# Opening of a two-block transformer kernel: modulation and the first two weight tiles, arranged by channel blocks

### What is the reference?

```python
c_act = silu(c)                                     # 1 x 1024
mod = c_act @ ada_w[0] + ada_b[0]                   # 1024 x 9216 matrix
sh1, sc1, g1, sh2, sc2, g2, sh3, sc3, g3 = split(mod, 9)
h = rms_norm(x, norm_g) * (1 + sc1) + sh1           # 256 x 1024
g, u = split(h @ w_in, 2)                           # w_in 1024 x 5632 (22 tiles of 1 MB)
x = x + 0.5 * g1 * ((silu(g) * u) @ w_out)          # w_out 2816 x 1024 (16 tiles of 0.7 MB)
...
```

### What was edited?

The columns of the first eight modulation tiles are regrouped, so that tile k holds the shift and the scale of channel block k (128 channels). Even tiles are summed on VectorE, odd ones on TensorE. As soon as a block's sums are there, the block is scaled (VectorE), shifted (ScalarE, once as the high part and once in full), and its low part made (GpSimd in place of VectorE); TensorE adds the block's products into both of the first two weight tiles (`open_part`). All large loads are issued by SyncE in one order at the start, with the first two weight tiles among the first two modulation tiles; the small loads move to ScalarE's queue. The next two modulation tiles (8 and 9) are summed after the first two weight tiles and tile 10 after them, where before 8 and 9 fell to the first two slots of the loop and 10 to the fourth. The spreading of the bias begins before the loop over the input tiles and ends in the third pair of output tiles.

```diff
@@ -581,15 +579,8 @@
         @block.sync
         def _(sp):
-            sp.dma_start(table[0:NB, :], a["rel_bias"]).then_inc(small_loaded, 16)
-            sp.dma_start(onehot[:, :], a["onehot"]).then_inc(small_loaded, 16)
-            sp.dma_start(lamp[:, :], a["a_lambda"].partition_broadcast(P).rearrange("q a n -> q (a n)")).then_inc(small_loaded, 16)
-            sp.dma_start(fgate_b[:, :], a["fgate_b"]).then_inc(small_loaded, 16)
-            sp.dma_start(prm[:, :], a["prm"]).then_inc(prm_loaded, 16)
             sp.dma_start(c_row, a["c_row"].partition_broadcast(P).rearrange("q a n -> q (a n)")).then_inc(c_row_loaded, 16)
             sp.dma_start(X[:, :, :], a["xT"]).then_inc(x_loaded, 16)
-
-            sp.wait_ge(mod_eaten, 2)
             def tiles(name, t0=0, n=None, i=None):
...
@@ -610,12 +601,18 @@
                     sp.dma_start(slot(raw, g), src).then_inc(w_loaded[g % RING], 16)
             def ffn(w_in, w_out):
-                tiles(w_in, 0, RING)
+                if w_in != "f00_in":
+                    tiles(w_in, 0, RING)
                 with sp.Fori(0, 3) as i:
                     tiles(w_in, RING, BODY, i)
                 tiles(w_in, 21, 1)
                 tiles(w_out)
+            for k in range(OPEN):
+                sp.dma_start(open_tile[k][:, :], a["ada"][k]).then_inc(open_loaded[k], 16)
+                if k < RAW_TILES:
+                    tiles("f00_in", k, 1)
+            tiles("f00_in", 2, 1)
             ffn("f00_in", "f00_out")
             for kind, t in A_ORDER:
                 tiles(f"a_{kind}{t}")
...
@@ -720,6 +717,10 @@
                     split(LIN[w_out].tile0 + 2 * m + 3)
                     presum(nxt, m - 1)
+            for k in range(DC):
+                pool.wait_ge(hh_ready, SET["n0"] + k + 1)
+                pool.wait_ge(open_shifted, k + 1)
+                nc.gpsimd.tensor_tensor(HL[:, k, :], QT[:, k, :], f32(HH[:, k, :]), ALU.subtract).then_inc(hl_ready, 1)
             pool.sem_inc(hidden_lo, 2)
             hidden(0, "f00_in", "f00_out", 1)
             second_lows("attA", OT)
...
+            def open_direct(k):
+
+                pe.wait_ge(open_loaded[k], 16)
+                w = open_tile[k][:, :].rearrange("p (k n) -> p k n", k=DC)
+                for m in range(2):
+                    for c in range(DC):
+                        last = mm(ps_direct[k][:, m:m + 1], w[:, c, m * P:(m + 1) * P], c_act[:, c:c + 1],
+                                  start=(c == 0), stop=(c == DC - 1))
+                last.then_inc(direct_ready, 1)
+
+            def open_part(t, k):
+
+                ln = LIN["f00_in"]
+                if k == 0:
+                    tile_wait(ln.tile0 + t)
+                    for m in range(2):
+                        freed_wait(ln.chunk0 + 2 * t + m, None)
+                w = wparts(ln.tile0 + t)
+                outs = [ps[:, BANK[ln.chunk0 + 2 * t + m], 0:SEQ] for m in range(2)]
+                if t == 0:
+                    pe.wait_ge(hh_ready, SET["n0"] + k + 1)
+                for m in range(2):
+                    for u in range(2):
+                        mm(outs[m], w[u][:, k, m * P:(m + 1) * P], HH[:, k, :], start=(k == 0 and u == 0), stop=False)
+                if t == 0:
+                    pe.wait_ge(hl_ready, SET["n0"] + k + 1)
+                for m in range(2):
+                    last = mm(outs[m], w[0][:, k, m * P:(m + 1) * P], HL[:, k, :], start=False, stop=(k == DC - 1))
+                    if k == DC - 1:
+                        last.then_inc(units_done, 1)
+
             def ffn(f, w_in, w_out, new, nxt, ada, raw_n=None):
                 ln = LIN[w_in]
                 more = ada is not None
                 raw = raw_n is not None
-                t0 = RAW_TILES if raw else 0
+                t0 = RAW_TILES if raw or f == 0 else 0
                 if raw:
                     raw_tile(w_in, 0, raw_n, mid=lambda: norm_sum(raw_n))
                     raw_tile(w_in, 1, raw_n)
...
+            open_direct(1)
+            open_part(0, 0)
+            open_part(0, 1)
+            open_direct(3)
+            open_part(0, 2)
+            for k in range(3):
+                open_part(1, k)
+            pe.wait_ge(line_ready, 1)
+            open_direct(5)
+            for k in (3, 4):
+                open_part(0, k)
+                open_part(1, k)
+            open_direct(7)
+            for k in range(5, DC):
+                open_part(0, k)
+                open_part(1, k)
+            ffn(0, "f00_in", "f00_out", None, 1, 10)
             differential()
...
@@ -1318,9 +1358,12 @@
             def load_mod(n, i=None):
-                if n >= 10:
-
+                if n >= OPEN + 2:
                     act.wait_ge(mod_eaten, at(i, 4, eaten(n - 2)))
+                elif n == OPEN:
+                    act.wait_ge(open_dots, 1)
+                else:
+                    act.wait_ge(direct_ready, 1)
                 src = a["ada"][n] if i is None else a["ada"][bass.ds(i * 4 + n, 1)].rearrange("a p f -> (a p) f")
                 act.dma_start(mod_ring[:, (n % 2) * TILE:(n % 2 + 1) * TILE], src).then_inc(mod_loaded[n % 2], 16)
...
@@ -1438,6 +1481,16 @@
                         f(silu[:, t % 2, :], TX[:, 2 * t, 0:SEQ], ACT.Silu, bias=TX[:, 2 * t, SEQ:SEQ + 1]).then_inc(freed["a"], 1)
                         act.wait_ge(freed["d"], FREE[q + 1][1])
                         f(GUH[:, t, :], graw[:, t % 2, :], ACT.Copy).then_inc(hidden_hi, 1)
+                elif n == 0:
+                    for t in range(RAW_TILES):
+                        q = ln.chunk0 + 2 * t
+                        act.wait_ge(units_done, CHUNK_UNIT[q])
+                        f(silu[:, t, :], ps[:, BANK[q], 0:SEQ], ACT.Silu).then_inc(freed["a"], 1)
+                        split(ln.tile0 + t + 3)
+                        act.wait_ge(freed["d"], FREE[q + 1][1])
+                        f(GUH[:, t, :], graw[:, t, :], ACT.Copy).then_inc(hidden_hi, 1)
+                        load_mod(ada + t)
+                    bias_part(1)
                 else:
                     split(ln.tile0 + 2)
                 with act.Fori(0, 3) as i:
...
@@ -1446,13 +1499,15 @@
                 for t in range(18 + t0, 22):
                     if t > 18 + t0:
                         slot_(t - 1)
+                    if n == 0:
+                        bias_part(t - 18)
                     if not more:
                         act.wait_ge(mem_loaded, 16)
                         for k in range(4 * (t - 20), 4 * (t - 19)):
                             f(SQ[:, k, :], MEM[:, k, :], ACT.Square).then_inc(squares_ready, 1)
                 slot_(21)
...
@@ -1470,8 +1525,8 @@
                     if more and m and ada + mod0 + m + 1 < ADA_TILES:
                         load_mod(ada + mod0 + m + 1)
                     split(lo.tile0 + 2 * m + 3)
-                    if n == 0 and m < 5:
-                        bias_part(m)
+                    if n == 0 and m == 2:
+                        bias_part(4)
                     if m:
                         if nxt in RSET:
                             raw_high(nxt, m - 1, FREE[lo.chunk0 + m - 1][1])
...
@@ -1609,37 +1664,43 @@
                         output(s - 1)
                 output(s1 - 1)
-            act.wait_ge(prm_loaded, 16)
-
-            for n in (0, 6, 1, 7, 2, 3, 4, 5):
-                if n < 6:
-                    act.dma_start(first_tile(n), a["ada"][n]).then_inc(first_loaded[n], 16)
-                else:
-                    act.dma_start(mod_ring[:, (n % 2) * TILE:(n % 2 + 1) * TILE], a["ada"][n]).then_inc(mod_loaded[n % 2], 16)
+            act.dma_start(prm[:, :], a["prm"]).then_inc(prm_loaded, 16)
+            act.dma_start(onehot[:, :], a["onehot"]).then_inc(small_loaded, 16)
+            act.dma_start(table[0:NB, :], a["rel_bias"]).then_inc(small_loaded, 16)
+            act.dma_start(lamp[:, :], a["a_lambda"].partition_broadcast(P).rearrange("q a n -> q (a n)")).then_inc(small_loaded, 16)
+            act.dma_start(fgate_b[:, :], a["fgate_b"]).then_inc(small_loaded, 16)
             act.wait_ge(vec_consts, 1)
-            f(c_act[:, :], col("c", 0, DC), ACT.Silu).then_inc(c_ready, 1)
+            step(f(act_scratch[:, :], eps[:, :], ACT.Silu))
             act.wait_ge(c_row_loaded, 16)
             f(c_row, c_row, ACT.Silu).then_inc(c_row_ready, 1)
+            act.wait_ge(prm_loaded, 16)
+            f(c_act[:, :], col("c", 0, DC), ACT.Silu).then_inc(c_ready, 1)
             act.wait_ge(x_loaded, 16)
             for k in range(DC):
                 square(0, k)
             act.wait_ge(units_done, 8)
             f(bias_row, ps[0:A_HEADS, OUT_BANKS[0], :], ACT.Copy).then_inc(line_ready, 1)
             act.sem_inc(freed["a"], 6)
-            act.wait_ge(lam_sum_ready, 1)
-            f(lam_exp[:, :], lam_sum[:, :], ACT.Exp).then_inc(lam_exp_ready, 1)
-            norm_root(0)
-            split(0)
-            split(1)
-
-            act.wait_ge(direct_ready, 1)
```

(134 more changed lines are left out.)

### What did one profiled run look like?

How to read it: one execution, slowest core, us unless ns; L and a number is a source line. 1 busy time by engine, 2 the same in 40 slices (tenths; PEclk the granted TensorE clock), 3 DMA queues, 4 the chain that set the end, 5 groups by cost and what they waited for, 6 DMA issues and landing times.

```text
span 2130.0 us, 30921 instructions
## 1 busy us (share of the span) xinstructions
PE 1784.6 (84%) x11480; PEld 1504.6 (71%) x11480; DVE 1732.5 (81%) x3006; ACT 860.7 (40%) x1352; POOL 538.3 (25%) x464
## 2 busy tenths in 40 slices
PE   4999898999999998999999999999655655555565
PEld 4998798999999987899899999989222222221221
DVE  5887777888988888754679998848999989998877
ACT  3443466544555446644455445564212112111101
POOL 0111002111001110211110002422565555445441
PEclk7999999999999998999999999999887678788678
DMA  7889733688868794254545444527999999999996
GB/s 317 316 315 365 297 129 139 247 315 293 295 248 322 299 330 162 102 203 165 181 160 191 166 178 160 197 100 299 412 422 422 422 422 422 422 423 422 422 423 259
DMA packets 88783, 606.25 MB, mean 285 GB/s; under 512 B 9763, under 2 KB 11059, under 8 KB 21468
## 3 DMA queue, kind: packets, MB, share of 16 engines
q1 hardware_dynamic: 37708, 245.03, 31.7%
q0 software_dynamic: 37040, 270.57, 30.6%
q10 hardware_dynamic: 13920, 89.15, 10.4%
HBM read 601.53 MB, written 3.18 MB: 284 GB/s over the span
## 4 chain that ended last, share of the span: by engine, by line
PE 23%; DVE 17%; DMA 16%; issue 3%; ACT 1%; POOL 1%; DVEq 0%; POOLq 0%; ACTq 0%
DMA row_pair<-in_peer_uv,mod_ring 16%; PE ps L806 12%; DVE row_pair L2534 3%; DVE w_lo L1872 3%; PE ps L1291 3%; PE ps L837 2%; DVE XTOK L2553 2%; DVE work L2304 2%; PE ps L938 2%; DVE SQ L2304 2%; PE ps L939 1%; POOL row_pair L778 1%; PE ps L869 1%; DVE work L1929 1%; PE ps L903 0%
## 5 line engine op out<-in xcount | busy, mean ns | idle before, releaser
L1872 DVE TENSOR_TENSOR w_lo<-raw,w_hi 128x2048 fp32r<-128x2048 f32 (+1 forms) x248 | 527.6, 2131 | 192.0 <-ACT w_hi L1313 191.3
L1291 PE MATMUL ps<-row_pair,diag 128*128 128x512 f32 x512 | 353.2, 855 | 269.5 <-ACT diag L1839 269.5
L1313 ACT ACTIVATE w_hi<-raw 128x2048 fp32r<-128x2048 f32 (+1 forms) x248 | 440.2, 1776 | 222.3 <-PE ps L939 72.8
L1291 PEld LDWEIGHTS ps<-row_pair,diag 128*128 128x128 f32 x512 | 135.8, 278 | 486.3 <-ACT diag L1839 324.1
L806 PE MATMUL ps<-HH,w_hi 128*128 128x256 f32 x1584 | 444.9, 281 | 0.7 <-DVE w_lo L1872 0.7
L806 PE MATMUL ps<-HH,w_lo 128*128 128x256 f32 x1584 | 443.1, 280 | 0.0
L806 PE MATMUL ps<-HL,w_hi 128*128 128x256 f32 x1584 | 441.9, 279 | 0.0
L778 POOL DMA_INDIRECT row_pair<-in_peer_uv,mod_ring x256 | 328.9, 1285 | 323.7 <-PE ps L1291 223.1
L2534 DVE SCALAR_TENSOR_TENSOR row_pair<-row_pair,HTOK 128x1024 f32<-128x1024 f32 x256 | 312.0, 1220 | 62.8 <-DMA row_pair<-in_peer_uv,mod_ring 60.4
L806 PEld LDWEIGHTS ps<-HH,w_hi 128*128 128x128 f32 x1584 | 297.0, 188 | 2.5 <-DVE w_lo L1872 1.3
L806 PEld LDWEIGHTS ps<-HL,w_hi 128*128 128x128 f32 x1584 | 297.8, 188 | 0.7 <-issue 0.7
(11 more groups left out here) (325 smaller groups left out, 3004.9 us busy)
## 6 DMA issues: line engine op xcount, KB each, us to landing
raw<-in_f_in SPq DMA_DIRECT2D x88, 1024.0 KB, 4.9
mod_ring<-in_ada ACTq DMA_DIRECT2D x74, 1024.0 KB, 7.1
raw<-in_f_out SPq DMA_DIRECT2D x64, 704.0 KB, 5.6
raw<-in_mix_a SPq DMA_DIRECT2D x16, 1024.0 KB, 4.8
raw<-in_mix_g SPq DMA_DIRECT2D x8, 1024.0 KB, 4.8
raw<-in_pq SPq DMA_DIRECT2D x8, 1024.0 KB, 4.8
first<-in_ada ACTq DMA_DIRECT2D x4, 1024.0 KB, 13.0
raw<-in_a_q SPq DMA_DIRECT2D x4, 1024.0 KB, 6.0
```

Of the source, the lines that this page charges most:

```text
L1291: last = mm(ps[:, 2 * t + c, :], diag[:, d, :], row_v(k)[:, c * 512:(c + 1) * 512], start=False, stop=False)
L1313: f(slot(w_hi, g), slot(raw, g), ACT.Copy).then_inc(hi_ready, 1)
L1872: v.tensor_tensor(slot(w_lo, g), slot(raw, g), f32(slot(w_hi, g)), ALU.subtract).then_inc(low["v"], 1)
```

### How fast was the old version?

| | us |
|---|---|
| time, median of 3 (lowest, highest) | 2137.85 (2131.92, 2138.10) |
| the profiled execution, its time | 2131.74 |
| its span | 2130.0 |
| TensorE busy | 1784.6 (84%) |
| VectorE busy | 1732.5 (81%) |
| ScalarE busy | 860.7 (40%) |
| GpSimd busy | 538.3 (25%) |
| 30 to 40 us: TensorE busy, DMA share, granted clock | 1.68 of 10, 1.02, 0.50 |
| 60 to 70 us: TensorE busy, DMA share, granted clock | 10.00 of 10, 1.00, 1.00 |
| 180 to 200 us: TensorE busy, DMA share, granted clock | 19.68 of 20, 0.99, 1.00 |

### Faster or slower?

The edit cost 0.51% of the run time.

| | before | after |
|---|---|---|
| time, median of 7 (lowest, highest) | 2135.79 (2131.24, 2138.10) | 2146.03 (2143.18, 2152.77) |
| ratio, 95% interval | 1 | 1.0051 (1.0037 to 1.0066) |
| the profiled execution: span | 2130.0 | 2144.6 |
| low part of the third tile done | 57.9 | 59.9 |
| low part of the fifth tile done | 68.3 | 77.8 |

The profiled execution of before was at the low end of its runs, so the spans differ by 14.6 us and the medians by 10.2 us. Of the 14.6 us, 11.4 us are there when the output tiles begin; from there to the first scores of the attention the two kernels need about the same time (87.7 and 87.2 us). The last 2.7 us come later and were not followed.

A forecast was written before the change was run, and what follows sets the result against it. The opening was taken as paid in full, TensorE running without a gap after it. Of 12 to 13 us gained there, 5 to 7 remain; with 2 to 3 in the output tiles, about 9 us: 2128.5 us, range 2120 to 2135.5.

The forecast's parts named there:

- The opening, put at 12 to 13 us ahead: Before the input-tile loop: last block scaled at about 40 us, two weight tiles done at about 45 us, before about 58.
- The wait at the fifth weight tile, put at about 5 us: Input-tile loop: fifth low part done at 61 to 63 us, TensorE idle some 5 us before; 5 to 7 us gain remain.
- 2 to 3 us in the output tiles: Output tiles: TensorE waited 4.9 us for low parts with DMA engines full; bias transfers leaving may give 2 to 3 us.
- The way to lose that was named: Opening: block sums on VectorE and TensorE end only at 50 us, fifth-tile and bias waits eat the rest; about 2142 us.

### Why was the prediction wrong?

The forecast was 2128.5 us (2120 to 2135.5), about 9 us faster; it became 2146.0 us, 10.2 us slower. The main cause is the modulation sums on TensorE: the column sums of four of the first eight tiles of the modulation matrix, the odd ones. Each takes 16 products with a single column, a new 128 x 128 block of weights for each, and four such tiles took 19.3 us of the engine that the change wanted to free. With 7 of 8 of these products left out the kernel took 0.9995 of the time of the kernel before, against 1.0051 with them.

- **The opening, put at 12 to 13 us ahead: this step failed.** The forecast had the last channel block scaled at about 40 us and two weight tiles done at about 45 us, where the kernel before had them done at about 58 us. Measured: scaled at 54.8 us and done at about 59.7 us, behind the kernel before. The mis-sized term is the column sums on TensorE, which the forecast's working doesn't price. The trace of the kernel before had their cost, for the two tiles that were summed so there:

```profile
21.04 10.63 PE L1139 MATMUL ps<-c_act,mod_ring 128*128 128x1 f32 x64 [1.69 <-DMA mod_ring<-in_ada]
```

Two tiles are 32 products, and these are 64 records, so each product leaves two records and one tile takes 5.3 us; whoever reads a record as a product prices a tile at half. Four tiles cost 3.8 to 6.8 us each. With the sums cut short the last block is scaled at 41.4 us, the third weight tile starts at 46.6 us and the fifth tile's low part (the remainder that VectorE makes of a weight tile) is done at 65.0 us: near the forecast's 40, 45 and 61 to 63 us. So the rest of the estimate held, for an opening in which these sums cost next to nothing.

- **The clock fell during these sums.** In the third of them the granted clock was 1.00 from 40.65 to 42.8 us and 0.61 from 42.8 to 45.0 us, with TensorE busy throughout; products ahead of it started 0.12 us apart, those behind it 0.21 us. The sum that ran wholly at the lower of the two levels (0.50, 1.2 GHz) took 6.82 us, the one that ran almost wholly at the higher (0.96) 3.75 us; at that price four would take 15.0 us, an estimate. But the sums are not all that goes with the lower level: with all of them on VectorE the clock was 0.53 from 40 to 50 us, without a single one-column product, against 0.66 in the kernel after and 1.00 with the sums cut short. How the 12 us of the sums divide between their work and slower products around them was not separated. The Trainium skill (TensorE: Matmul & The Clock Gate, Part 1: The HAM clock gate) says that the gate is set by how busy the engine has been. Taken by the profile's busy share, the trace doesn't bear that out: TensorE was busy 10.00 of 10 us from 30 to 40 us, at a granted clock of 0.51.

- **Why another engine didn't help.** VectorE waited 13.3 us for these sums from 20 to 80 us. Moved to VectorE, which then is busy 29.20 of 30 us from 20 to 50 us, they still leave the kernel at 1.0023. The sums are too much for either engine to hide behind the loads: in the kernel after the DMA engines stood still from 42 to 54 us (share 0.01) while TensorE was still at the opening.

- **The wait at the fifth weight tile, put at about 5 us: right in size and place.** It was 6.2 us, and as described it comes from modulation tiles 8, 9 and 10 standing ahead of the fifth tile's low part on VectorE, with tile 10's load issued only when tile 8 is summed. The forecast left out what follows: after the gap TensorE starts again at the lower clock (products 0.21 us apart). The fifth tile's low part is 9.5 us behind the kernel before (77.8 less 68.3), the output tiles 11.4 us. It also left out the bias transfers. With modulation tiles 10 and 11 moved behind the low part, the wait moved to the eighth tile, where the load of modulation tile 12, issued behind the bias write, took 12.9 us to land. With the bias put back as well that load took 5.0 us, TensorE's idle time was 1.8 us, and the ratio 1.0024. The order alone left 1.0049, the bias alone 1.0039. The Trainium skill (DMA: Bandwidth & Descriptors, Queues, rings and completion order) says that each DMA engine takes the descriptors of a ring in order. The 12.9 against 5.0 us agree with that, but don't show that the order is all of it: weight loads on SyncE's queue at the same time took 9.5 and 9.0 us with the write and 5.7 and 5.8 us without it.

- **2 to 3 us in the output tiles, for the bias transfers that leave them: not there.** TensorE's wait for low parts fell from 4.9 to 3.4 us, yet from the first output product to the first scores it took 87.7 us, against 87.2 us before. Nor is the wait the transfers' doing: with nothing but the bias put back among the output tiles (the tiles of `w_out`), the wait was 2.5 us and the stretch 84.5 us; with the new order on VectorE besides, 3.3 and 87.2 us.

- **The way to lose that was named** was a chain of block sums in strict order, at the lower clock, that ends only at 50 us, with the waits after it eating the rest. That is the way it went, and further: the chain ended at 54.8 us. The forecast put this way at 2142 us, still within 0.3% of the kernel before; to a time slower by over 0.3%, which was measured, it gave 4 chances in 100.

The shortened sums, the new order on VectorE and the bias put back together moved the start of the output tiles from 183.0 to 162.6 us, 12.4 + 8.3 us to within 0.3 us, and 9.0 us ahead of the kernel before (171.6 us). So these account for the loss. The time was then 0.9970 of the kernel before, 4 to 9 us less where the forecast had 9 us; and as that kernel leaves out most of the sums, no run here shows a kernel with all its work that is faster than before. Not tried: TensorE's first product now waits until 11.9 us for the small loads (5.7 us before), and the norm's sum and the first column sum stand behind it.

### What carries over to other kernels?

Price a step on TensorE by its measured duration per call in the trace, and check how many records one product leaves before dividing. Products with one column each come with loads of weights, and here they were no cheaper than wide ones: a record with one column took 0.12 or 0.21 us, by the clock, as did a product with 256 columns. The clock fell during them too, although TensorE counted as busy all the while: products started 0.12 us apart ahead of such a sum and 0.21 us behind it. When work is moved ahead of a steady loop, follow the loop's first round too: the buffers that the opening holds, the loads that are issued late because of it, and the other transfers that are under way then.

### What was not expected of the hardware?

- A product with one column left two records, each as long as a product with 256 columns: 6.82 us for 32 records at a granted clock of 0.50, 3.75 us at 0.96.
- TensorE at 10.00 of 10 us busy had a granted clock of 0.51, and the clock fell from 1.00 to 0.61 during a sum of one-column products in which the engine was never idle.
- A load of 1 MB took 12.9 us to land behind a 1 MB write on its queue with the DMA engines full (share 0.99 from 58 to 90 us), and 5.0 us without that write (share 0.86). Loads on the other queue went from 9.5 and 9.0 to 5.7 and 5.8 us.
- Swapping the sum of a modulation tile and the low part of a weight tile on VectorE in every slot of a loop, with the same work, cost 13 us (1.0051 to 1.0113): VectorE then waited 2.4 us for ScalarE in every slot, and three slots took 19.7 us in place of 15.8 us.
